# A hybrid decoder layer on eight cores: the first two units share the first weights, one latent quarter gets its own landing place, and the last norm is split between two engines

### What is the reference?

```python
h = rms_norm(x, norm_g)
z = h @ w_in                       # q_r, k_r, v_r, g_r, c_q, c_kv, k_pe, g_m, mg_r, mg_m
ret_o, ret_state = ret_mixer(q_r, k_r, v_r)            # chunkwise retention
p_ret = (head_rms(ret_o) * silu(g_r)) @ w_br_ret
q = (rms_norm(c_q, q_norm_g) @ w_uq)                   # low-rank queries
c_kv = rms_norm(c_kv, kv_norm_g); k_pe = rope(k_pe)    # the shared latent
mla_o = mla_mixer(q_nope, q_pe, c_kv, k_pe, w_uk, w_uv) * silu(g_m)
merged = sigmoid(mg_r) * p_ret + sigmoid(mg_m) * (mla_o @ w_br_mla)
y = x + merged @ w_out
y_prompt, y_sample = rms_norm(y_p, final_gain), rms_norm(y_s, final_gain)
```

### What was edited?

1. The halves of the first two row tiles are loaded one after the other with the first two weight items between them, and the tensor engine computes the first two units woven: two inner blocks of unit 0, the same two of unit 1, then the next two, and so on. ScalarE's and VectorE's lists open with the weights instead of the rows.
2. The first latent quarter is loaded to a place of its own (`ct_raw`, memory that gate weights leave), behind the last but one gate, and is split from there; `GM` is loaded after that split. The third gate weight is asked for ahead of the stores of the new latents.
3. The decode steps `up` and `new` are cut in parts that stand in the lists by themselves.
4. The last norm sums squares by halves. VectorE multiplies each half by the gain ahead of the scale, and then VectorE scales the first half and ScalarE the second; each group of rows is stored by one DMA instead of two.
5. All step lists are new.

```diff
@@ stage 1, SyncE
+            y, p = divmod(m, 2)
-            sp.dma_start(xr[:, 0, c], T["x_turned"][0][:, c]).then_inc(x_in[0] if y else gain_in, 16)
+            sp.dma_start(xr[:, p, c], T["x_turned"][p][:, c]).then_inc((gain_in, second_in, *x_in)[m], 16)
...
         load_first(0)
         load_w(0)
         load_first(1)
-        for i in range(1, RING):
+        load_w(1)
+        load_first(2)
+        load_first(3)
+        for i in range(2, RING):
             load_w(i)
-        load_x(1)
@@ stage 1, TensorE
+        def first_pair():
+            arrive = {s[2].start: i + 1 for i, s in enumerate(stream) if s[4] == 0}
+            for k in (0, 1, NKT, NKT + 1, 2, 3, NKT + 2, NKT + 3, 4, 5, NKT + 4, NKT + 5, 6, 7, NKT + 6, NKT + 7):
+                n, k = divmod(k, NKT)
+                t.wait_ge(S["xlo"], 2 * (k // (NKT // 2)) + n + 1)
+                if n == 0 and arrive.get(k, 0) > 0:
+                    t.wait_ge(S["wlo"], arrive.get(k, 0))
+                i = three(t, bk[:, bank(n), 0:RW], xt[0][:, n, k], xt[1][:, n, k], wa[VU][0][:, k], wa[VU][1][:, k], k == 0, k == NKT - 1)
+                if k == NKT - 1:
+                    i.then_inc(S["proj"], 1)
@@ stage 2, SyncE
+        sp.wait_ge(S["glo"], 1)
+        load_gate(sp, T, E, 2)
         sp.wait_ge(first.S["ktl"], OT + 1)
...
+            if i == NGATES - 2:
+                sp.wait_ge(S["passed"], len(clear_runs(first.taken)))
+                sp.wait_ge(S["glo"], NGATES - 1)
+                sp.dma_start(E["ct_raw"][:], T["CT"][:, :, 0:SEQ // 4].rearrange("c p t -> p c t")).then_inc(E["sem"]["ct0"], 16)
@@ stage 3, SyncE, ScalarE, VectorE
+            if b:
-            sp.dma_start(ct[1][:, :, c].bitcast(F32), ...).then_inc(ct_in[b], 16)
+                sp.dma_start(ct[1][:, :, c].bitcast(F32), ...).then_inc(ct_in[b], 16)
...
-        for to, src in ((hide[:], T["hide"]), (fold[:], T["fold"]), (gm[:], T["GM"][:, :, 0:OWN].rearrange("a p t -> p a t"))):
+        for to, src in ((hide[:], T["hide"]), (fold[:], T["fold"])):
             sp.dma_start(to, src).then_inc(tab, 16)
+        sp.wait_ge(S["ctv"], 1)
+        sp.dma_start(gm[:], T["GM"][:, :, 0:OWN].rearrange("a p t -> p a t")).then_inc(tab, 16)
...
+                if u == 0:
+                    a_.wait_ge(before["gate"], NGATES)
-                copy(ct[0][:, :, c], ct[1][:, :, c].bitcast(F32), "cth")
+                copy(ct[0][:, :, c], ct[1][:, :, c].bitcast(F32) if u else E["ct_raw"][:], "cth")
@@ stage 4, ScalarE
+            elif s[0] == "sqa":
+                a.wait_ge(S["res"], turn["y", g, 0] + 1)
...
+                a.activation(junk[0:r, 0:BLK], xr[0:r, g, 0:BLK], ACT.Square, accum_out=ss[0:r, 0, g:g + 1]).then_inc(S["sqa"], 1)
             elif s[0] == "norm":
...
-                a.activation(junk[0:r], xr[0:r, g], ACT.Square, accum_out=ss[0:r, g:g + 1]).then_inc(S["sq"], 1)
+                a.activation(junk[0:r, BLK:], xr[0:r, g, BLK:], ACT.Square, accum_out=ss[0:r, 1, g:g + 1]).then_inc(S["sq"], 1)
+                a.wait_ge(S["rs"], n + 1)
+                a.wait_ge(S["ahead"], n + 1)
+                a.activation(xr[0:r, g, BLK:], scaled[g][0:r, BLK:], ACT.Copy, scale=rstd[0:r, g:g + 1]).then_inc(S["fin2"], 1)
@@ stage 4, VectorE
+                v.tensor_tensor(scaled[g][0:r, BLK:], xr[0:r, g, BLK:], fg[0:r, BLK:], ALU.mult).then_inc(S["ahead"], 1)
...
-                for e in range(HALVES):
-                    v.scalar_tensor_tensor(xr[0:r, g, c], xr[0:r, g, c], rstd[0:r, g:g + 1], fg[0:r, c], ALU.mult, ALU.mult).then_inc(S["fin"], 1)
+                v.tensor_scalar(xr[0:r, g, 0:BLK], scaled[g][0:r, 0:BLK], rstd[0:r, g:g + 1], None, ALU.mult).then_inc(S["fin"], 1)
@@ step lists: SCALAR, VECTOR, their first steps
-1:ready.0 1:half_x.0 1:w.0 1:half_x.1 1:w.1 1:w.2 1:x.1 1:w.3 1:unit.0
+1:w.0 1:w.1 1:half_x.0 1:half_x.1 1:w.2 1:w.3 1:ready.0 1:half_x.2 1:half_x.3 1:unit.0
-1:half_gain.0 1:half_x.0 1:w.0 1:half_gain.1 1:half_x.1 1:w.1 1:w.2 1:gain.1 1:x.1 1:w.3 1:unit.0
+1:w.0 1:half_gain.0 1:w.1 1:half_x.0 1:half_gain.1 1:half_gain.2 1:w.2 1:half_x.1 1:half_gain.3 1:half_x.2 1:w.3 1:half_x.3 1:unit.0
@@ step lists: SCALAR, VECTOR, the end of stage 2
-2:ge.15 2:up.0 3:ct.0.0 3:ct.1.0 3:keys.0.0
+2:ge.15 3:ct.0.0 3:ct.1.0 2:up.0 3:keys.0.0
-2:nat.7 2:up.0 3:uv.0.0 3:ct.0.0 3:nil.0.0 3:ct.1.0 3:keys.0.0
+2:nat.7 2:prob.3 3:ct.0.0 2:up.0 2:up.1 3:nil.0.0 2:up.2 3:uv.0.0 3:ct.1.0 3:keys.0.0
```

More of the change, by code:

```diff
@@ L1496, in _ @@
                     v.reciprocal(rinv[rows(e)], den[:]).then_inc(S["rinv"], 1)
-            elif s == "up":
+            elif s == "up" and i == 0:
                 v.wait_ge(S["rinv"], 4)
@@ L1501, in _ @@
                 v.tensor_scalar(oc, bk[:, 6, 0:KL], rinv[:], None, ALU.mult).then_inc(S["oc"], 1)
+            elif s == "up" and i == 1:
                 v.wait_ge(S["up"], 1)
                 v.tensor_copy(ol, bk[:, 7, 0:2 * NQ].rearrange("p (c n) -> p c n", c=2)).then_inc(S["ol"], 1)
+            elif s == "up":
                 v.wait_ge(S["up"], 2)
@@ L1659, in _ @@
                 j.then_inc(S["gate"], 1)
-            elif s == "new":
+            elif s == "new" and i == 0:
                 for c in range(2):
@@ L1663, in _ @@
                 t.transpose(bk[0:ROPE, 6, 2 * DEC_T:3 * DEC_T], ke[0:DEC_T], ident[0:DEC_T, 0:DEC_T]).then_inc(S["new"], 1)
+            elif s == "new":
                 t.wait_ge(S["lnl"], 2)
@@ L1933, in _ @@
                 c = slice(u * BLK, (u + 1) * BLK)
-                low(ct[1][:, :, c], ct[1][:, :, c].bitcast(F32), ct[0][:, :, c], "ctv")
+                low(ct[1][:, :, c], ct[1][:, :, c].bitcast(F32) if u else E["ct_raw"][:], ct[0][:, :, c], "ctv")
             elif kind == "uv":
@@ L2130, in merge @@
     xr, fg = sb("y_x", [P, OT + 1, D_MODEL], F32, A["early"] + 8 * NKT * TOK), sb("y_fg", [P, D_MODEL], F32, A["gain"])
-    ss, ms, rstd, half = sb("y_ss", [P, OT + 1]), sb("y_ms", [P, OT + 1]), sb("y_rstd", [P, OT + 1]), sb("y_half", [P, 1])
+    ss, ma, ms, rstd, half = sb("y_ss", [P, 2, OT + 1]), sb("y_ma", [P, OT + 1]), sb("y_ms", [P, OT + 1]), sb("y_rstd", [P, OT + 1]), sb("y_half", [P, 1])
+    scaled = E["w"][0:OT + 1]
     LOW_ROW = 32
@@ L2137, in merge @@
     bk = E["bank"]
-    names = "half blank filled whi wlo ohi olo sig branch mul add mhi mlo y dec dadd res sq mean rs fin".split()
+    names = "half blank filled whi wlo ohi olo sig branch mul add mhi mlo y dec dadd res sqa sq pre ahead mean rs fin fin2".split()
     S = {x: sem("y_" + x) for x in names}
@@ L2291, in _ @@
                 r = GROUPS[g][1]
+                v.wait_ge(S["res"], turn["y", g, HALVES - 1] + 1)
+                v.wait_ge(S["sqa"], n + 1)
+                v.tensor_scalar(ma[0:r, g:g + 1], ss[0:r, 0, g:g + 1], 1.0 / D_MODEL, EPS, ALU.mult, ALU.add)
+                v.tensor_tensor(scaled[g][0:r, BLK:], xr[0:r, g, BLK:], fg[0:r, BLK:], ALU.mult).then_inc(S["ahead"], 1)
+                v.wait_ge(S["ahead"], n + 1)
                 v.wait_ge(S["sq"], n + 1)
-                v.tensor_scalar(ms[0:r, g:g + 1], ss[0:r, g:g + 1], 1.0 / D_MODEL, EPS, ALU.mult, ALU.add).then_inc(S["mean"], 1)
+                v.scalar_tensor_tensor(ms[0:r, g:g + 1], ss[0:r, 1, g:g + 1], 1.0 / D_MODEL, ma[0:r, g:g + 1], ALU.mult, ALU.add).then_inc(S["mean"], 1)
                 v.wait_ge(S["rs"], n + 1)
-                for e in range(HALVES):
-                    c = slice(e * BLK, (e + 1) * BLK)
-                    v.scalar_tensor_tensor(xr[0:r, g, c], xr[0:r, g, c], rstd[0:r, g:g + 1], fg[0:r, c], ALU.mult, ALU.mult).then_inc(S["fin"], 1)
+                v.wait_ge(S["pre"], n + 1)
+                v.tensor_scalar(xr[0:r, g, 0:BLK], scaled[g][0:r, 0:BLK], rstd[0:r, g:g + 1], None, ALU.mult).then_inc(S["fin"], 1)
+            elif s[0] == "ahead":
+                g, n = s[1], ORDER.index(s[1])
+                r = GROUPS[g][1]
+                v.wait_ge(S["res"], turn["y", g, 0] + 1)
+                v.wait_ge(S["wlo"], NL - 1)
+                v.tensor_tensor(scaled[g][0:r, 0:BLK], xr[0:r, g, 0:BLK], fg[0:r, 0:BLK], ALU.mult).then_inc(S["pre"], 1)
     @block.tensor
@@ L2447 @@
[L2447 to L2454, removed]
@@ L2455 @@
-3:score.4.2 3:value.2.2 3:value.2.3 3:turn.3.2 3:turn.3.3 3:value.3.0 3:score.4.3 3:value.3.1 3:fold.2.0 3:turn.4.0 3:value.3.2 3:score.5.0 3:value.3.3
-3:turn.4.1 3:norm.0.0 3:turn.4.2 3:score.5.1 3:score.5.2 3:score.5.3 3:turn.4.3 3:fold.3.0 3:value.4.0 3:keys.2.0 3:value.4.1 3:keys.2.1 3:turn.5.0 3:value.4.2
-3:value.4.3 3:keys.2.2 3:keys.2.3 3:turn.5.1 3:score.6.0 3:score.6.1 3:value.5.0 3:turn.5.2 3:turn.5.3 3:score.6.2 3:score.6.3 3:fold.4.0 3:values.1.0
-3:value.5.1 3:values.1.1 3:turn.6.0 3:value.5.2 3:score.7.0 3:values.1.2 3:values.1.3 3:turn.6.1 3:score.7.1 3:value.5.3 3:values.1.4 3:score.7.2 3:score.7.3
@@ L2459 @@
-3:values.1.5 3:value.6.0 3:turn.6.2 3:values.1.6 3:values.1.7 3:value.6.1 3:score.8.0 3:turn.6.3 3:score.8.1 3:value.6.2 3:fold.5.0 3:value.6.3 3:turn.7.0
```

(74 more changed lines are left out.)

100 lines of the change are left out of this document (53 added, 47 removed).

### What does the profiler show before the change?

The page is one execution under the profiler, slowest core; times in us unless marked ns, Lnnn a source line. Parts: engine busy times, 40 slices in busy tenths (PEclk is TensorE's granted clock), DMA queues, the critical chain, the costliest instruction groups (busy, mean ns, idle before and its releaser), DMA issues. The chain is left out here.

```text
span 682.7 us, 10691 instructions; the slowest of 8 cores (675.9 to 682.7 us)
## 1 busy us (share of the span) xinstructions
PE 633.8 (93%) x3923; PEld 552.1 (81%) x3923; DVE 416.2 (61%) x833; ACT 313.5 (46%) x624; POOL 106.6 (16%) x152
## 2 busy tenths in 40 slices
PE   3899999999999999999979999997899999998995
PEld 2787788999998898887669987896788898887863
DVE  4644555567445443224565878776579787886944
ACT  3722444334314322112234457773378656686622
POOL 0123222220121210222212425011100000000000
PEclk9999999999999999999969999998999999999998
DMA  8873434423445320152633376228200000596001
GB/s 253 259 233 80 110 81 129 138 69 102 135 141 145 91 64 24 34 157 61 188 83 102 108 195 201 61 73 207 52 0 1 1 1 1 172 316 226 3 0 64
DMA packets 38772, 74.46 MB, mean 109 GB/s; under 512 B 7440, under 2 KB 23200, under 8 KB 38080
## 3 DMA queue, kind: packets, MB, share of 16 engines
q1 hardware_dynamic: 38000, 69.06, 35.4%
q0 software_dynamic: 720, 4.72, 2.1%
HBM read 65.99 MB, written 7.78 MB: 108 GB/s over the span
## 5 line engine op out<-in xcount | busy, mean ns | idle before, releaser
L133 PE MATMUL bank<-f_w,f_xt 128*128 128x512 f32 (+1 forms) x336 | 123.3, 367 | 13.9 <-DVE f_w L704 13.9
L135 PE MATMUL bank<-f_w,f_xt 128*128 128x512 f32 (+1 forms) x336 | 121.5, 362 | 0.0
L134 PE MATMUL bank<-f_w,f_xt 128*128 128x512 f32 (+1 forms) x336 | 121.4, 361 | 0.0
L133 PEld LDWEIGHTS bank<-f_w,f_xt 128*128 128x128 f32 x336 | 63.8, 190 | 23.7 <-issue 10.5
L135 PEld LDWEIGHTS bank<-f_w,f_xt 128*128 128x128 f32 x336 | 63.7, 190 | 9.4
L134 PEld LDWEIGHTS bank<-f_w,f_xt 128*128 128x128 f32 x336 | 63.8, 190 | 8.5
L599 ACT ACTIVATE m_kw_hi<-f_kr 128x512 fp32r<-128x512 f32 (+2 forms) x20 | 11.0, 566 | 93.7 <-POOL f_kr L498 74.4
L756 DVE TENSOR_TENSOR m_kw_lo<-f_kr,m_kw_hi 128x512 fp32r<-128x512 f32 (+1 forms) x16 | 11.1, 692 | 55.1 <-ACT m_kw_hi L599 55.1
L133 PE MATMUL bank<-e_xo,e_gw_hi 128*128 128x264 f32 x128 | 38.6, 302 | 1.4 <-DVE e_gw_lo L1340 1.4
L1927 DVE TENSOR_TENSOR t_pt<-bank,t_pt 128x512 fp32r<-128x512 f32 x48 | 32.2, 687 | 8.4 <-ACT t_pt L1877 7.6
L134 PE MATMUL bank<-e_xo,e_gw_hi 128*128 128x264 f32 x128 | 37.3, 292 | 0.0
(11 more groups left out here) (428 smaller groups left out, 1766.0 us busy)
## 6 DMA issues: line engine op xcount, KB each, us to landing
f_raw<-in_w_in SPq DMA_DIRECT2D x23, 512.0 KB, 6.6
e_gw_raw<-in_w_in SPq DMA_DIRECT2D x16, 512.0 KB, 4.7
f_rows<-in_x_all SPq DMA_DIRECT2D x14, 512.0 KB, 6.3
f_x<-in_x_turned SPq DMA_DIRECT2D x13, 512.0 KB, 4.8
e_w<-in_w_branch SPq DMA_DIRECT2D x8, 512.0 KB, 7.4
e_wo<-in_w_out SPq DMA_DIRECT2D x1, 4096.0 KB, 20.9
between_ZG<-d_zg SPq DMA_DIRECT2D x16, 132.0 KB, 1.9
e_z<-between_ZG SPq DMA_DIRECT2D x2, 1056.0 KB, 11.4
```

The source lines that it names most:

```text
L133: pe.matmul(out, lh, rh, start=start, stop=False)
L134: pe.matmul(out, lh, rl, start=False, stop=False)
L135: return pe.matmul(out, ll, rh, start=False, stop=stop)
```

### What were the times without the change?

| what | value |
|---|---|
| time, median of 3 | 686.0 us (684.57 to 703.68) |
| the profiled execution's own time | 684.61 us |
| its span, slowest core | 682.7 us (cores 675.9 to 682.7) |
| busy: PE, weight load, VectorE, ScalarE, GpSimd | 633.8, 552.1, 416.2, 313.5, 106.6 us |
| PE busy, 0 to 10 us, 10 to 20 us | 0.00, 6.15 us |
| PE busy, 340 to 350 us; granted clock | 6.52 us; 0.55 |
| PE busy, 460 to 470, 470 to 480, 480 to 490 us | 5.62, 9.28, 7.09 us |
| granted clock in these three | 0.87, 0.79, 0.83 |
| share of DMA in these three | 0.69, 1.03, 0.19 |
| PE busy, 670 to 680 us | 4.66 us |

### What did the forecast say?

PE, busy 93% of the span, bounds the kernel, so only its idle time can be won. 1.5 + 3.5 + 0.7 + 1.5 = 7.2 us, plus a little clock near 470 us, gave 678.0 us, 8 in 10 between 672.5 and 683.5.

### What happened to the run time?

Run time went down by 0.54%.

The changed kernel takes 680.66 us (median), the kernel before in the same measurement 684.71 us: a ratio of 0.9946, 95% interval 0.9929 to 0.9963, which is 3.7 us. The profiled execution after took 680.87 us (684.61 before).

A forecast was written before the change was run, and what follows sets the result against it.

The forecast's parts named there:

- The step on the quarter: Stage 2 to 3: first latent quarter split ahead of the last decode step, queue relieved; 3.5 us won of 6.9.
- the next wait: Stage 2 to 3: the rotary keys, coming through a full DMA queue, still bound the scores by their arrival.
- the split delay the decode output: Stage 2 to 3, on VectorE: the quarter's split was to delay the decode output by some 0.7 us.
- The start: First two units, woven: the 48 matmuls end near 27 us instead of 28.29, about 1.5 us won.
- a wait for the fourth weight item: First two units: PE idles 2.88 us for it; woven, with twice the work per item, that wait should go.
- The wait behind it, for the second tile's rows: First two units: a short wait near 16 us, behind a first matmul about 2.5 us later, near 13 us.
- The end: Last norm: 1.2 us less, against a last store twice as long; 0.7 us won.
- the 1.2 of the sum: Last norm: square falls from 1.06 us to about half, scalings of 1.42 us together run side by side; 1.2 us less.
- the charge for one store of twice the size: End of the kernel: a last store twice as long, set against 1.2 us less in the norm, leaving 0.7 us won.
- The rest: Finer decode steps, early gate weight and new lists, taken together as about 1.5 us.
- PE's wait for the query norm's sums: Near 345 us, where the clock falls to 0.55: the wait was to stay.

### Why was the prediction right in the outcome and wrong in several of its steps?

It said 678.0 us, 672.5 to 683.5, most likely within 2%; it is 680.66 us, within the range, faster by 0.5%. The direction held and the size was overrated: the terms summed up to 7.2 us and the forecast lay 8.0 under the 686.0 of the table; 3.7 us came in the slowest core's time and 5.5 us in the mean of the cores. That the number came so near has luck in it: measured beside the change, the kernel before took 684.71 us, 1.3 less than the 686.0 that the forecast started from, and terms that were too large stood beside one that was too small.

**The main cause of the 4 us.** The stretch from the first matmul of the decode output to the first of the merge fell from 151.6 to 147.4 us on the mean core. Two parts of the change made it. The new order of the attention steps alone, put into the kernel before, takes the stretch to 149.3 us. In that order one more step of values stands ahead of the first scores, and PE does it in the time that six of eight cores had waited 0.5 to 2.9 us for the rotary keys (1.1 us on the mean of all eight, 0.1 with the new order). PE's idle time in the stretch fell by 1.2 us (8.83 to 7.63) with that, the loss at half clock by 0.6 (4.3 to 3.6). Counted by matmuls, 0.3 of the 2.3 us are won ahead of the first keys, where the two lists do not differ, another 1.4 by about 25 us after the decode output, around the first scores, and the last 0.7 only 50 to 90 us after it, where the new order differs too and PE idles as long as before: what makes these 0.7 us is not shown. The first quarter's early place and split, put on top of the new lists, give another 1.7 us: with the quarter taken back out of the changed kernel the stretch is 149.1 us. These two are shown by the stretch, in one profiled execution of each kernel; over all executions compared, the order alone took 0.7 us off the mean span, and in the slowest core's time the intervals are too wide to show either alone.

**The step on the quarter: 3.5 us forecast, 1.7 measured in the stretch.** The prediction gave 3.5 us to the split, moved ahead of the decode's last step, and said that the rotary keys still bound the scores. That the 3.5 us lie near the 4.2 us won in this stretch is luck: the rest came from the order of the attention steps, which stood in another term. The quarter alone, put into the kernel before, changed nothing that could be measured in the time (ratio 1.0014, 0.9985 to 1.0042), and 0.5 us in the stretch. The first keys did start 3.2 us earlier after the decode output, but PE then waited 3.9 to 5.4 us for the low part of the value weights, which VectorE there makes behind the decode output and two clears of the key tile of 1.76 us each. In the changed kernel that new wait is 2.2 us on the mean core instead of 3.3 us for the quarter, and no core waits for the rotary keys. There the decode output is cut in parts, and the first clear runs while VectorE would wait for PE; whether this or the new attention order lets the quarter pay was not taken apart. The failed step is that of the next wait: the prediction looked for it in the DMA queue, and it was on VectorE. With the weights' low part moved ahead of the clears it only moved again, to the low part of the first keys (2.8 to 3.9 us). On the slowest core of the changed kernel the split of the value weights was free to run once PE had read them for the decode output, at about 469.3 us; it ran at 472.54, behind the second clear and the output's last part. From the timeline:

```profile
467.30 1.96 PE L1737 MATMUL bank<-d_os,e_uv 128*128 128x16 f32 x16 [0.38 <-DVE d_os L1532]
...
469.87 1.76 DVE L1976 MEMSET t_k<- 32x2048 f32 x1 [0.38 <-issue]
...
472.54 1.22 DVE L1964 TENSOR_TENSOR t_uv_lo<-e_uv,e_uv_hi 128x1024 fp32r<-128x1024 f32 x1
```

The Trainium skill says of these engines' queues (Perfetto Trace Analysis, Tensor Engine Instruction (MATMUL, LD_WEIGHTS)): "ACT/DVE/GPSIMD are strict FIFO". By that rule a step that is ready waits behind those ahead of it; the trace agrees, with these 3.2 us.

The early place with the old order of the split is worth nothing in the stretch (148.95 us beside 149.11 without the quarter). Nor did the split delay the decode output in the changed kernel, which the prediction put at 0.7 us: on the slowest core it ran at 463.54 us for 1.23, and the first step of the output had its input from PE only at about 465.6. In the kernel before with the quarter alone PE's first wait in the decode output did grow, from 0.7 to 1.2 us.

**The start: 1.5 us forecast, 0.07 measured** (28.82 to 28.75 us on the mean core). The first two units were to save a wait for the fourth weight item, and that wait went, as said. The first matmul was put at 13 us and came at 14.06: the prediction reckoned with the time of both weights' splits ahead of the rows, but not with ScalarE standing idle for 2.36 us before the second one, until that item lands. The wait behind it, for the second tile's rows, was 1.15 us, at 18.4 us on the slowest core instead of 16. Behind that wait four cores ran their matmuls 0.23 us apart and began the third unit at 27.7 to 28.0 us; the four others ran the first 7 to 11 of them 0.43 us apart and began it at 28.9 to 30.3. So the 28.75 us stand beside the 27 of the forecast mainly for two things that it did not have: 1.1 us from the later first matmul and 0.9 us of the mean from the slow pace. A second flaw was hidden by this. With the rows ahead of the weights the third unit begins 5.1 us earlier, and stage 2 only 0.4: the units behind wait for a weight item, 2.0 to 3.4 us on every core where it was 0.2 to 0.3. Here a gain in the first two units was not a gain at the end of the stage.

**The end: 0.7 us forecast, 0.3 measured** (8.06 to 7.73 us from the last matmul to the end, mean core). The norm itself is shorter by 1.0 us, 4.15 to 3.11 on the slowest cores, near the 1.2 of the sum. The failed term is the charge for one store of twice the size: 0.5 in the sum, and 0.7 measured on the mean core (3.9 to 4.6 us from the last scaling to the end), 0.9 on the slowest. That the store makes it is a reading: no run has the new norm with two stores.

**The rest: 1.5 us forecast for the finer decode steps, the early gate weight and the new lists; more measured.** The order of the attention steps, one of these lists, alone took 2.3 us off its stretch; stage 2 up to the decode output won 1.6 us, and stage 1 behind the first two units lost 0.5. The term had no working and was too small. PE's wait for the query norm's sums, said to stay, fell from 3.5 us on every core to between 2.1 and 2.6. PE's idle time in stage 2 fell by 3.1 us. No run took the finer decode steps, the early gate weight and the new list of stage 2 apart, so their shares stay open.

### What carries over to other kernels?

When a wait is taken away, look for the next one on every engine that feeds the same matmuls, not only in the queue that looks full: with the first latent quarter loaded and split early in the kernel before, 3.2 us won for the keys became 3.9 to 5.4 us of wait for the values. Work that PE can do without the late operand, put ahead of the first use of it in the list, covers a wait: the new attention order left 0.1 us of 1.1 on the mean core. With lists in order, test each part alone and on top of the others: in the stretch the quarter was worth 0.5 us alone and 1.7 on top of the rest of the change.
